# Attention scores in two passes of eight heads, with weight products spread between the key tiles

### What does this kernel compute?

```python
def rmsnorm(x, g):
    return x * lax.rsqrt(jnp.mean(x * x, axis=-1, keepdims=True) + EPS) * g

def stick_breaking_mixer(xn, w_in, w_out):
    q, k, v, gate = jnp.split(xn @ w_in, 4, axis=-1)          # each 2048 wide, 16 heads of 128
    ...
        z = jnp.einsum('bqhd,bkhd->bhqk', q[:, lo:hi], k[:, :hi]) * scale
        strict = jnp.arange(hi)[None, :] < jnp.arange(lo, hi)[:, None]
        log_beta = jax.nn.log_sigmoid(z)
        log_1m_beta = jnp.where(strict, jax.nn.log_sigmoid(-z), 0.0)
        between = lax.cumsum(log_1m_beta, axis=3, reverse=True) - log_1m_beta
        a = jnp.where(strict, jnp.exp(log_beta + between), 0.0)
        o = jnp.einsum('bhqk,bkhd->bqhd', a, v[:, :hi])
    ...
    return (o * jax.nn.silu(gate)) @ w_out

def short_conv_mixer(xn, w_in, conv_w, conv_b, w_out):
    b_gate, c_gate, u, gate = jnp.split(xn @ w_in, 4, axis=-1)
    y = causal_depthwise_conv3(c_gate * u, conv_w) + conv_b
    return (b_gate * y * jax.nn.silu(gate)) @ w_out

# layer i: x = x + mixer_i(rmsnorm(x, norm_g[i]), ...)
```

### Which lines change?

The scores are made in two passes of eight heads, each over the 16 tiles of x, so that there are 32 half tiles (`TILES`); a key weight load now holds two tiles of D for eight heads. x is loaded, cast and cut for each pass; its squares are summed in the first alone. The first pass's scores are masked and read when the second begins, and its softplus runs within the second pass, into a buffer of its own. Of the four query groups three are made at once (`AT_ONCE`), and the fourth, with the first two gate groups, is made as 24 wide pieces, one in the `absorb` of each of the first 24 half tiles. The gates are now three wide groups and one native one (four native tiles); of the third wide one two pieces stand ahead of the weighing stage and six in it. The loads' order and the banks follow from this.

```diff
...
+PASSES = 2
+HALF = HEADS // PASSES
+UNITS = HALF // GROUP
+TILES = PASSES * KT
+
 SEEN = tuple(SPAN * (BLOCKS - t) for t in range(TB))
 MASK_AT = tuple(sum(SEEN[:t]) for t in range(TB))
 Z_AT = tuple(HEADS * sum(SEEN[t + 1:]) for t in range(TB))
 ZS = HEADS * sum(SEEN)
-PARTS = ((0, Z_AT[0]), (Z_AT[0], ZS))
-Z_CHUNKS = tuple((0, h, h + GROUP, h // GROUP, 0) for h in range(0, HEADS, GROUP)) \
-    + tuple((1, h, h + GROUP, h // GROUP, GROUP * SEEN[0]) for h in range(0, HEADS, GROUP)) \
-    + ((2, 0, 6, 4, 0), (2, 6, HEADS, 5, 0), (3, 0, HEADS, 4, 6 * SEEN[2]))
-A_TILES = ((3, 2, 1), (0,))
+ZH_AT = tuple(HALF * sum(SEEN[t + 1:]) for t in range(TB))
+ZH = HALF * sum(SEEN)
+Z_CHUNKS = ((0, 0, GROUP, 0, 0), (0, GROUP, HALF, 1, 0), (3, 0, HALF, 1, GROUP * SEEN[0]), (1, 0, HALF, 2, 0), (2, 0, HALF, 3, 0))
 Z_PRODUCTS = 3 * len(Z_CHUNKS)
...
-WIDE_GATES = 2
+WIDE_GATES = 3
...
-BANKS_Q = (0, 1)
-BANKS_QT = (2, 3)
-BANK_SSQ = 4
-BANK_RSB0 = 5
-BANKS_QP = (6, 7)
-BANKS_NG = (6, 7)
+BANKS_WIDE = (6, 7)
+BANK_SSQ = 0
+BANK_RSB0 = 1
+BANKS_QP = (4, 5)
+BANK_NG = 4
 BANK_U = 0
 BANK_O = 3
...
+AT_ONCE = 3
+BETWEEN = HALVES * (W_GATE + 2 - AT_ONCE)
+LEAD = 3
...
+    early = [what for w in range(W_Q, W_Q + AT_ONCE) for what in wide(w)]
+    for g in range(TILES // 2):
+        early.append(("k", g, 0))
+        if 2 * g < BETWEEN:
+            early.append(("wide", AT_ONCE + g // PIECES, g % PIECES))
...
-                act.dma_start(xr[:, n % X_BUFFERS, :], x_k[n] if n < KT else x_v[n - KT]).then_inc(xk_landed[n % X_BUFFERS], 16)
+                act.dma_start(xr[:, n % X_BUFFERS, :], x_k[n % KT] if n < TILES else x_v[n - TILES]).then_inc(xk_landed[n % X_BUFFERS], 16)
 
...
+            def qp_high(n, c):
+
+                unit = UNITS * n + c
                 act.wait_ge(qp_ready, unit + 1)
-                wait(act, scored, kt - 1)
-                nc.scalar.activation(qp[:, kt % 2, 0, columns], ps[:, BANKS_QP[unit % 2], 0:width], ACT.Copy,
-                                     scale=prm[:, G_AT + kt:G_AT + kt + 1]).then_inc(qp_hi, 1)
-
...
-            for n in range(HALVES, HALVES * GROUPS):
+            for n in range(HALVES, HALVES * AT_ONCE):
                 w_high(n)
-                if n in (HALVES * GROUPS - 5, HALVES * GROUPS - 3):
-                    x_load((n - HALVES * GROUPS + 5) // 2)
+                if n in (HALVES * AT_ONCE - 5, HALVES * AT_ONCE - 3):
+                    x_load((n - HALVES * AT_ONCE + 5) // 2)
+            xk_high(0)
+            xk_square(0)
+            w_high(HALVES * AT_ONCE)
             qp_high(0, 0)
-            xk_high(0)
+            x_load(2)
+            w_high(HALVES * AT_ONCE + 1)
             qp_high(0, 1)
-            xk_square(0)
-            qp_high(0, 2)
-            x_load(2)
-            for kt in range(KT):
-                xk_high(kt + 1)
-                if kt + 1 < KT:
-                    xk_square(kt + 1)
-                    for c in range(len(CHUNKS)):
-                        qp_high(kt + 1, c)
-                x_load(kt + 3)
-                if kt == KT - 1:
+            w_high(HALVES * AT_ONCE + 2)
+            for n in range(TILES):
+                xk_high(n + 1)
+                if n + 1 < KT:
+                    xk_square(n + 1)
+                if n == Z_READ:
                     root(1, P, TB)
-                if KT - 4 <= kt < KT - 2:
-                    w_high(HALVES * W_GATE + 2 * (kt - KT + 4))
-                    w_high(HALVES * W_GATE + 2 * (kt - KT + 4) + 1)
...
+                    qp_high(n + 1, 0)
+                if n < BETWEEN:
+                    w_high(HALVES * AT_ONCE + LEAD + n)
+                x_load(n + 3)
+                if n + 1 < TILES:
+                    qp_high(n + 1, 1)
+                if n == SOFTPLUS_AT:
+                    softplus_abs(0)
+                if n == SOFTPLUS_AT + 1:
+                    softplus_exp(0)
+                if n == SOFTPLUS_AT + 2:
+                    softplus_ln(0)
+                if n == SOFTPLUS_AT + 4:
+                    softplus_high(0)
+                if n == GATE0_AT:
+                    gate_silu(0)
+                if n == GATE1_AT:
+                    gate_silu(1)
...
+            for n in range(TILES):
+                if n == 2:
+                    q_copy(AT_ONCE - 1)
+                if n == Q3_AT + 3:
+                    q_copy(AT_ONCE)
+                if n == GATE0_AT + 2:
+                    gate_copy(0)
+                if n == GATE1_AT + 2:
+                    gate_copy(1)
+                xk_low(n + 1)
+                if n + 1 < KT:
+                    add_squares(n + 1)
+                if n == Z_READ:
                     dve.wait_ge(ssq_done, 1)
                     inverse_rms(1, ps[:, BANK_SSQ_T, 0:TB], rs_t[:, :])
-                if KT - 4 <= kt < KT - 2:
-                    w_low(HALVES * W_GATE + 2 * (kt - KT + 4))
-                    w_low(HALVES * W_GATE + 2 * (kt - KT + 4) + 1)
-            dve.wait_ge(mask_landed, 16)
-            dve.wait_ge(scored, KT)
-            for chunk in Z_CHUNKS[GROUPS:] + Z_CHUNKS[0:GROUPS]:
-                z_mask(*chunk)
-            softplus_sum(0)
+                if n + 1 < TILES:
+                    qp_low(n + 1, 0)
+                if n < BETWEEN:
+                    w_low(HALVES * AT_ONCE + LEAD + n)
+                if n == Z_READ:
+                    dve.wait_ge(mask_landed, 16)
+                    dve.wait_ge(scored, KT)
+                    for chunk in Z_CHUNKS:
+                        z_mask(0, *chunk)
+                if n + 1 < TILES:
+                    qp_low(n + 1, 1)
+                if n == Q3_AT:
+                    q_scale(AT_ONCE)
+                if n == SOFTPLUS_AT + 3:
+                    softplus_sum(0)
+                if n == SOFTPLUS_AT + 5:
+                    softplus_low(0)
...
+            def wide_part(n, m0=0, m1=3 * PART_KT):
+
+                w, i = divmod(n, HALVES)
+                if i == 0 and m0 == 0:
+                    if w < W_GATE + 2:
+                        pe.wait_ge(q_ready, w - 1)
+                    else:
+                        pe.wait_ge(gate_copied, 1)
+                    if w == W_GATE + 1:
+                        pe.wait_ge(rs_steps, RS_STEPS + 1)
+                wide(w, i, BANKS_WIDE[w % 2], xqh, xql, m0, m1)
+
+            def absorb(n, c):
+
+                pass_, kt = divmod(n, KT)
+                if c == 0 and kt % 2 == 0:
+                    wait_landed(pe, ("k", n // 2, 0))
                 if kt == 0:
-                    pe.wait_ge(q_ready, min((h1 - 1) // GROUP + 1, GROUPS))
-                wait(pe, qp_lo, unit - 1)
-                for h in range(h0, h1):
-                    last = nc.tensor.matmul(ps[:, BANKS_QP[unit % 2], Q * (h - h0):Q * (h - h0 + 1)],
-                                            slot(("k", kt, 0))[:, P * h:P * (h + 1)], q_s[:, h, :], start=True, stop=True)
-                last.then_inc(qp_ready, 1)
+                    pe.wait_ge(q_ready, UNITS * pass_ + c + 1)
+                wait(pe, qp_lo, UNITS * (n - 1) + c + 1)
+                for i in range(GROUP):
+                    h = HALF * pass_ + GROUP * c + i
+                    m = P * (HALF * (kt % 2) + GROUP * c + i)
+                    last = nc.tensor.matmul(ps[:, BANKS_QP[c], Q * i:Q * (i + 1)], slot(("k", n // 2, 0))[:, m:m + P], q_s(h), start=True, stop=True)
+                    if i == GROUP - 1:
+                        last.then_inc(qp_ready, 1)
+                    elif n < BETWEEN:
+                        wide_part(HALVES * AT_ONCE + n, 3 * c + i, 3 * c + i + 1)
 
...
+            def scores(n, c):
+
+                kt = n % KT
                 if c == 0:
-                    pe.wait_ge(xk_lo, kt + 1)
-                    pe.wait_ge(qp_lo, len(CHUNKS) * (kt + 1))
-                qh, ql = (qp[:, kt % 2, part, :].rearrange("p (h n) -> p h n", h=HEADS) for part in range(2))
-                first, end = Z_PRODUCTS * c // len(CHUNKS), Z_PRODUCTS * (c + 1) // len(CHUNKS)
-                n = 0
+                    pe.wait_ge(xk_lo, n + 1)
+                    pe.wait_ge(qp_lo, UNITS * (n + 1))
+                    if n == 0:
+                        pe.wait_ge(rs_copied, 1)
+                    if n == KT:
+                        pe.wait_ge(z_read, len(Z_CHUNKS))
+                qh, ql = (by_head(qp[:, n % 2, part, :], HALF) for part in range(2))
+                first, end = Z_PRODUCTS * c // UNITS, Z_PRODUCTS * (c + 1) // UNITS
+                i = 0
                 for t in range(TB):
-                    xh, xl = x_tile(t, kt)
+                    xh, xl = x_tile(t, n)
                     for product in range(3):
                         x, q = (xl if product == 1 else xh), (ql if product == 2 else qh)
                         for of, h0, h1, bank, c0 in Z_CHUNKS:
                             if of == t:
-                                if first <= n < end:
+                                if first <= i < end:
```

(148 more changed lines are left out.)

259 lines of the change are left out of this document (126 added, 133 removed).

### What does the profiler show before the change?

One profiled execution on the slowest core, in us unless ns is written; L12 is line 12 of the kernel. 1 busy time (PEld: TensorE's weight loads), 2 busy tenths in 40 slices (PEclk: granted clock), 3 DMA queues, 4 the chain that ended last, 5 costly groups with the idle time before them and its releaser, 6 DMA issues.

```text
span 646.5 us, 10273 instructions; the slowest of 8 cores (642.7 to 646.5 us)
## 1 busy us (share of the span) xinstructions
PE 624.3 (97%) x4374; PEld 553.7 (86%) x4374; DVE 351.8 (54%) x475; ACT 297.7 (46%) x376; POOL 1.2 (0%) x9
## 2 busy tenths in 40 slices
PE   6999999999999999999999999999999999999796
PEld 5655999999999999999999965689999999999553
DVE  3787443343554363333433389972665554654996
ACT  4665433333438172332332277853444444244584
POOL 0000000000000000000000000000000000000000
PEclk8899999999999999999999999999999999999699
DMA  8999999964578542777676599999999999999993
GB/s 238 323 341 332 335 321 334 328 226 164 186 238 269 189 155 96 222 229 227 213 228 212 173 309 336 340 338 340 328 334 341 338 331 340 333 338 333 341 336 123
DMA packets 28736, 178.66 MB, mean 276 GB/s; under 512 B 3404, under 2 KB 3532, under 8 KB 8140
## 3 DMA queue, kind: packets, MB, share of 16 engines
q1 hardware_dynamic: 23712, 168.90, 78.9%
q10 hardware_dynamic: 4980, 9.12, 4.6%
HBM read 177.48 MB, written 0.52 MB: 275 GB/s over the span
## 4 chain that ended last, share of the span: by engine, by line
PE 74%; DMA 19%; DVE 4%; ACT 2%; SPq 1%; issue 0%; DVEq 0%
DMA ring<-w_wide 19%; PE ps L1166 14%; PE ps L1059 11%; PE ps L957 11%; PE ps L1123 9%; PE ps L1032 8%; PE ps L1142 8%; PE ps L970 8%; DVE w_low L292 2%; PE ps L1089 2%; PE ps L1075 1%; ACT w_high L377 0%; ACT softplus_sb L428 0%; SPq L348 0%; DVE z_masked L670 0%; ACT softplus_sb L424 0%
## 5 line engine op out<-in xcount | busy, mean ns | idle before, releaser
L292 DVE TENSOR_TENSOR w_low<-ring,w_high 128x1024 fp32r<-128x1024 f32 x156 | 186.0, 1220 | 122.1 <-ACT w_high L377 121.7
L377 ACT CAST w_high<-ring 128x1024 fp32r<-128x1024 f32 x156 | 158.3, 1047 | 145.9 <-PE ps L957 49.9
L1166 PEld LDWEIGHTS ps<-x_gained,ring 128*128 128x128 f32 x768 | 89.1, 192 | 1.7
L1166 PE MATMUL ps<-x_gained,ring 128*128 128x72 f32 x768 | 88.3, 274 | 0.0
L1059 PE MATMUL ps<-qp,x_halves 128*128 128x288 f32 (+2 forms) x528 | 78.5, 297 | 0.0
L1142 PEld LDWEIGHTS ps<-u,ring 128*128 128x128 f32 x512 | 68.6, 191 | 3.0
L1059 PEld LDWEIGHTS ps<-qp,x_halves 128*128 128x128 f32 x528 | 69.2, 190 | 0.0
L1142 PE MATMUL ps<-u,ring 128*128 128x72 f32 x512 | 66.9, 266 | 0.0
L1123 PE MATMUL ps<-a,x_halves 128*128 128x180 f32 (+5 forms) x432 | 63.3, 303 | 0.0
L1032 PE MATMUL ps<-q_scaled,ring 128*128 128x72 f32 x512 | 62.9, 271 | 0.1
L1032 PEld LDWEIGHTS ps<-q_scaled,ring 128*128 128x128 f32 x512 | 61.9, 192 | 0.4 <-issue 0.3
(11 more groups left out here) (132 smaller groups left out, 669.2 us busy)
## 6 DMA issues: line engine op xcount, KB each, us to landing
ring<-w_wide SPq DMA_DIRECT2D x78, 1024.0 KB, 25.5
ring<-w_n SPq DMA_DIRECT2D x24, 1024.0 KB, 23.0
ring<-w_k SPq DMA_DIRECT2D x16, 1024.0 KB, 37.3
ring<-w_v SPq DMA_DIRECT2D x16, 1024.0 KB, 7.3
ring<-w_g SPq DMA_DIRECT2D x8, 1024.0 KB, 8.4
last_x<-w_wide SPq DMA_DIRECT2D x6, 1024.0 KB, 27.1
x_raw<-x_k ACTq DMA_DIRECT2D x16, 256.0 KB, 9.4
x_raw<-x_v ACTq DMA_DIRECT2D x16, 256.0 KB, 4.9
```

The source lines that it names most:

```text
L292: return engine.tensor_tensor(wl[:, n % SPLITS, :], raw_part(w, i), wh[:, n % SPLITS, :].bitcast(F32), ALU.subtract)
L377: nc.scalar.copy(wh[:, n % SPLITS, :], raw_part(w, i)).then_inc(w_hi, 1)
L1166: last = nc.tensor.matmul(ps[:, BANKS_NATIVE[stage % STAGES], Q * i:Q * (i + 1)], weights[:, kt, :], x1g[:, kt, :], start=kt == 0, stop=kt ...
```

### How long did it take before?

| what | before |
|---|---|
| time, median of 3 runs | 649.15 us (647.44 to 649.36) |
| the profiled execution: its own time | 648.22 us |
| its span on the slowest core | 646.5 us |
| granted TensorE clock, mean | 0.985 |
| busy: PE, DVE, ACT | 624.3, 351.8, 297.7 us |
| moved by DMA | 178.66 MB, mean 276 GB/s |
| weight cast on ScalarE (L377), mean | 1047 ns |
| weight difference on VectorE (L292), mean | 1220 ns |

### Faster or slower?

Slower: a run takes 2.4% more time than it did.

| what | before | after |
|---|---|---|
| time, median | 648.76 us (4 runs) | 664.43 us (4 runs, 662.95 to 666.06) |
| ratio to before | | 1.0243, 95% interval 1.0228 to 1.0258 |
| the profiled execution: its own time | 648.22 us | 662.95 us |
| its span on the slowest core | 646.5 us | 661.2 us |
| granted TensorE clock, mean of that core | 0.985 | 0.974 |

The changed kernel is 15.7 us slower. An execution in which the cores of one half of the chip were granted a clearly lower clock and took longer is left out of the ratios; in two runs further down every execution was like this on cores 4 to 7, and these two are compared by cores 0 to 3 alone.

The account below looks back on a forecast made before the run. The weight stream (DMA) bounded the opening, TensorE the key tiles; the later part, with a full DMA queue, kept its length. 6.4 us less TensorE work against 16 us lost to x gave net +10 us: 659 us, range 641 to 675.

Parts of the forecast that it names:

- x is late: Scores: x fetched twice through two buffers, loop 6.25 us per tile, about 1 us over, some sixteen tiles, 16 us lost.
- The step that failed: ScalarE, from x landing to the next issue into that buffer: cast, square, query copy, weight cast, 2.8 us.
- A wide piece among the half tiles: Between the key tiles: twenty-four pieces of wide products on TensorE at 1.40 us each, 33.6 us added.
- The start of the weighing stage: Weighing stage: eight wide pieces leave it, 11.2 us less.
- The opening: Opening query products, following the weight stream: twelve heads first instead of sixteen, a quarter of 56.76 us, 14.2 us shorter.
- four terms of work: TensorE: opening 14.2 us less, wide pieces 33.6 more, native gate tiles 14.4 less, weighing 11.2 less; stated net 6.4 less.
- The strongest way to the other side: x loads land in 7.5 us or less, the loop hides behind TensorE, about 643 us; chance of faster 0.28.

### Why was the prediction right in its direction, and where its sum was off?

The kernel became 15.7 us slower (648.8 to 664.4 us, ratio 1.024). The forecast was 10 us slower, 659 us, in a range of 641 to 675.

**The cause.** TensorE's own work for the attention stages became shorter, but the stages that were to overlap no longer fit round it. Two things carry most of the loss: x that lands late for the half tiles, and a gap at the start of the weighing stage. With two more raw buffers for x, and its loads issued up to two half tiles earlier, the ratio to the kernel before fell from 1.024 to 1.013 (7.3 us less). With only the start of the weighing stage reordered, so that ScalarE scales the first u ahead of a weight cast and a silu and a wide piece stands between the first two weighing tiles, it fell to 1.014 (6.7 us less). With both it was 1.006: 12.1 of the 15.7 us are these two. Each ratio is to the kernel before on the same chip.

**x is late: right as a mechanism, and the term was too large.** The prediction said that x, now fetched for each of 32 half tiles through two buffers, would pace the stage at 6.25 us for each of sixteen, and put 16 us on it. The chain after does run from load to load, with 9 to 10.4 us of landing time in each turn (9.7 in the mean, as forecast), but a half tile took 5.54 us. The step that failed is the time from landing to the next issue into that buffer, taken as 2.8 us: cast, square, query copy and weight cast one after another. ScalarE's row of the changed kernel shows 1.4:

```profile
85.61 0.62 ACT L446 CAST x_halves<-x_raw 128x512 fp32r<-128x512 f32 x1 [2.76 <-DMA x_raw<-x_k]
86.14 0.63 ACT L451 ACTIVATE sq_tile<-x_raw 128x512 f32<-128x512 f32 x1
86.67 0.48 ACT L458 ACTIVATE qp<-ps,prm 128x288 fp32r<-128x288 f32 x1
86.99 0.33 ACTq L437 DMA_DIRECT2D x_raw<-x_k  x1
87.05 1.03 ACT L418 CAST w_high<-ring 128x1024 fp32r<-128x1024 f32 x1
```

The load stands behind the weight cast in the program, yet it went out at 86.99, ahead of the cast's start at 87.05; the following turns up to 142 us show the same. Here an issue waited for its semaphores and not for the engine to finish. What held it was VectorE's difference of x, from 86.27 to 86.96. The tiles up to 142 us lost some 5 us. With four buffers the scores ended 7.8 us earlier (217.9 against 225.7 us, medians of the eight cores) and the kernel took 7.3 us less. So late x cost about 8 us, half of its term.

**A wide piece among the half tiles: priced too high.** The prediction took 1.40 us for each of 24, 33.6 us. A half tile with a piece took 5.02 us and one without 3.92, so a piece cost 1.1 us and all of them 26 us. This error of 7 us works the other way: TensorE's own work shrank by more than the forecast said.

On why a load of 256 KB takes so long: it landed in a median of 9.3 us while the weight queue kept the DMA share at 1.00 (60 to 142 us), and in 3.5 us between 200 and 230 us, where the share was 0.60. The Trainium skill, "DMA: Bandwidth & Descriptors", section "Queues, rings and completion order", says that each DMA engine takes packets from its queues in turn. The trace agrees in that a load which ScalarE issues lands later when the weights that SyncE issues keep the DMA engines full; no run here shows the order of the packets.

**The start of the weighing stage: missed.** The prediction took 11.2 us off this stage for the eight wide pieces that leave it and counted no wait; it came out 4.6 us shorter. One of these pieces had stood between the first two weighing tiles and had covered ScalarE's work there. Now TensorE stood still for 2.6 us until the first u was scaled, behind a silu with its table load of 1.28 us and a weight cast of 1.03 us, and the 27 products after it took 7.08 us at half clock instead of 3.79. With short dummy products in the same gap they took 4.03. Without the wait and the half clock, 5.9 us, the stage would have come out 10.5 us shorter, near the forecast. The Trainium skill, "ScalarE: Activation LUTs", section "What ACT_TABLE_LOAD costs", gives about 1283 ns for a table load and about 1380 ns of drain beside it. The trace agrees with the first, 1.28 us. It shows no drain: at the first gate the load ran from 193.20 to 194.48 us, right behind a copy that ended at 193.19, and the silu began at 194.50.

**The opening: half of its term.** The prediction shortened the opening by a quarter of the weight stream, 14.2 us. TensorE did finish its queries early: the first product with the key weights began at 52.8 us instead of 66.0. But the second thing it needed then was the first wide piece that the change put between the tiles, and that piece landed only at 54.7 us, was cut, and let TensorE go on at 57.2. After this wait of 4.1 us it ran at half clock up to 63 us. The first scores began 7 us earlier than before (64.3 against 71.5), not 14. The stream was the limit, and what follows it was still in the stream.

**Half clock: missed.** The prediction had no term for it. On the slowest core the mean granted clock of the stretches 60 to 80, 140 to 160 and 180 to 200 us was 0.91 to 0.92, where the kernel before had 1.00. Each holds, or follows directly on, a wait of TensorE of 1.2 us or more; on other cores some of these stretches stayed at 1.00. With dummy products put at four places, and what the real products wait for left as it was, the kernel took 4.0 us less, although nine of the products stood at the second gate, where there was no wait, and cost 2 us. So waits that add up to 14 us cost more than 14 us.

**The sum.** The forecast was 6 us less work and 16 us of x, +10. (Its four terms of work add up to 6.2 us less, not the 6.4 it states; nothing hangs on that.) On the slowest cores the traces show 12.8 us less work: 13.3 at the opening, 14.6 at the native gates and 10.5 in the weighing less, against 25.6 more in the scores, each without its losses. And they show 29 us given back: 7 at the opening, 16 in the rest of the scores, of which late x is about half, and 6 at the start of the weighing. What is not x among the 16 lies at the change of passes and at the first gate, with waits of 1.2 and 1.3 us and of 2.2 us and the half clock behind them; these were not measured apart. That the forecast landed in its range was luck in part: x at twice its size stood in for the terms that were missing, and the pieces, 7 us cheaper than priced, made up for some of them. The strongest way to the other side, loads of x that land in 7.5 us or less, did not come: they took 9.3.

What stays open: the 3.7 us that are left with both causes taken away. A wait of 4.0 us for the first wide piece, 1.4 us for the first gate's silu and 1.3 us for VectorE's query copy, behind the masking, at the change of passes are still in that trace; none of them was taken away by itself. A run that was to hide the wait for the silu moved the second gate's transposes, where there was no wait.

### What carries over to other kernels?

A stage that is cut into shorter steps keeps the latency of its loads: divide the time from issue to landing, in the stretch where the queue is full, plus the time to free the buffer, by the number of buffers, and compare it with the new step, before counting the saving. When work is moved away from between two steps, ask what it was covering: here a piece of 1.4 us was taken out, and a wait of 2.6 us and 3.3 us of half clock appeared. Each wait of TensorE of one or two microseconds may cost more than its length. And before a wait is filled or moved away, find by its time which of two equal steps it belongs to: two edits here went to the second gate while the wait stood at the first.

### What did the runs show of the hardware?

- A DMA issue on ScalarE's queue goes out while the engine is still at work on an instruction in front of it (86.99 us, with the query copy in front of it running to 87.15 and the weight cast before it in the program starting at 87.05).
- A wait of 2.6 us was enough to bring TensorE's clock to its lower level (1.2 of 2.4 GHz; 0.53 in the mean from 258 to 262 us): the next 27 products took 7.08 us instead of 3.79, although TensorE had been busy for some 50 us before. With short dummy products in a gap of the same length they took 4.03 us.
- A load of 256 KB took 9.3 us to land with the weight queue full, and 9.2 us with four buffers in use instead of two; it took 3.5 us at a DMA share of 0.60.
- Six wide products of 512 columns set one by one between float32 products added 1.1 us to a half tile (5.02 against 3.92 us); in a row of their own they took 1.40 us.
